# Hybrid encoder layer on eight cores: own tokens first in SyncE's load list, GpSimd's x loads held behind them, and new instruction sequences

## The chip, the cores and the metric

The kernel runs on the 8 cores of one Trainium2 chip, each core with one eighth of the tokens and no exchange between them. The metric is the device time of the slowest core in microseconds, the median of several executions. PE and TensorE mean the same engine here, as do DVE and VectorE, ACT and ScalarE, POOL and GpSimd, SP and SyncE.

## The reference, cut to what matters

```python
h = rms_norm(x, norm1_w)                       # x: 2048 tokens x 1024
z = h @ w_in                                   # one projection, columns split
g_q, g_k, g_v, g_r, g_low, s_q, s_k, s_v = split(z)
o_gla = gla_mixer(...)    # 4 heads, decay from log_sigmoid(g_low @ w2 + b) / 16, state over all earlier tokens
o_swa = swa_sink_mixer(...)  # window of own chunk + previous chunk of 64, sinks, partial rotary by positions
x = x + concat(o_gla, o_swa) @ w_out
x = x + conv_ffn(rms_norm(x, norm2_w), w_up, conv_w, conv_b, w_down)   # D_FF 2816, conv width 3, SiLU gate
return rms_norm(x, final_norm_w)
```

## The kernel before

**Work of a core.** A core owns 256 tokens. It also reads the 128 tokens before them (window keys and the halo of the convolution), so its own block `x_own` is 384 tokens wide, held as 8 blocks of 128 features. All matrix products are done in three passes: each operand is split into a high part in fp32r (written by ACT) and a low part, the remainder (written by DVE), and `three()` (L547 to L549) multiplies high by high, high by low and low by high. So no product can begin before ACT and then DVE have been over its operands.

**The own side.** `rstd` sums the squares of the own tokens over the features on PE (L614, from ACT's `square0` and `square1`, with the ones of `consts`). `h0`/`h_lo0` and `h1`/`h_lo1` form the high and low parts of norm1 times x for the first and second half of the features; they need `params` (which holds norm1). Then the projections `sk sv sq0 sq1 sq2 sq3 k0 ...` follow (chunks `w_0`, `w_1`, ... of a weight stream, 512 KB each, in four slots at first: `w_4` may be loaded only when the product of `w_0`, which is `sk`, has been filled, and so on). `rope` on DVE (L1326 to L1337, 11 kinds of step) makes the angles from `pos` and the constants, `tables` (L1544 to L1562) makes small tables from `consts` and `w2`.

**The prefix.** The state that enters a core's tokens depends on all earlier ones. Each core recomputes it from 14 tiles of 128 earlier tokens, last tile first: `cols_i` and `rows_i` (x with features, and with tokens, on the partitions) are loaded by GpSimd and split; `Ka_i`, `Kb_i` project onto keys and gate inputs with `wkl`; `lowT_i`, `pre_i`, `cum_i` make the decays; `KXa_i` to `KXd_i` accumulate x times decayed key in `kx_ps`. GpSimd computes 1/rms of each tile (L525 to L528).

**The rest.** After the prefix: two state products, output projection, feed-forward over 22 blocks, final norm. That part isn't touched.

**Order.** Each engine follows a list written out in `ORDER` (L121 to L163): `sp` and `loads` are the transfers that SyncE and GpSimd issue at the start, in order, `pe`, `act` and `dve` the work items up to the state products. An engine does its items strictly in that order and waits at each for its semaphores. The bank of `own_ps` that a step of PE uses is its index in the list modulo 2, so a new list may also change which earlier step must have been read out. GpSimd's start is

```python
pool.memset(w2_raw[:], 0.0).then_inc(sem("w2_zero"), 1)
for item in ORDER["loads"]:
    first_load(pool, item)
    if item == "pos":
        pool.memset(nhalf[:], -0.5)
        ...
```

and its later loads (`load_cols`, `load_rows`, tile i into buffer i mod 2) wait until PE has used the tile two before.

Of the kernel before, what the change touches and what calls it, by code (L numbers as in the profile page):

```python
# [119 lines left out]

ORDER = {  # L121
    "sp": """
        wkl0 own0 w_0 own1 w_1 w_2 wkl1 wlow w_3 wkl2 window wkl3 w_4 w_5 w_6 masks w_7
# [4 lines left out]
    "pe": """
        rstd sk sv sq0 rope_sk Ka_0 Kb_0 svT2 rope_sq0 Ka_1 lowT_0 sq1 pre_0 Kb_1 rope_sq1 sq2 lowT_1 cum_0 low
        rope_sq2 pre_1 KXb_0 KXc_0 KXa_0 KXd_0 Ka_2 sq3 cum_1 Kb_2 rope_sq3 KXc_1 KXa_1 score1_0 KXb_1 lowT_2 KXd_1  # L130
        k0 pre_2 Ka_3 Kb_3 k1 cum_2 lowT_3 q1 pre_3 KXb_2 KXa_2 KXc_2 KXd_2 q0 cum_3 score0 Ka_4 svT0 Kb_4 KXb_3
        KXa_3 lowT_4 KXc_3 pre_4 KXd_3 Ka_5 Kb_5 cum_4 v0 v1 KXc_4 lowT_5 KXb_4 score1_1 KXa_4 pre_5 KXd_4 gk Ka_6
        Kb_6 v2 rcol cum_5 v3 KXb_5 KXc_5 lowT_6 KXa_5 svT1 pre_6 KXd_5 vA r0 Ka_7 Kb_7 cum_6 r1 KXa_6 lowT_7 KXc_6
        pre_7 KXb_6 KXd_6 vB r2 Ka_8 cum_7 Kb_8 r3 lowT_8 KXc_7 turn0 pre_8 KXa_7 KXb_7 pv0 KXd_7 turn11 cum_8 Ka_9
# [21 lines left out]
        cum_1 rope_sq3 Kb_2 score1_0 w_7 cols_3 q_first rows_2 w_8 pre_2 glo_2 w_9 Kb_3 k0 cum_2 w_10 k1 pre_3 w_11
        glo_3 q1 cols_4 rows_3 q0 cum_3 lowb rows_4 Kb_4 cols_5 score0 pre_4 glo_4 cum_4 w_12 rows_5 Kb_5 cols_6
        w_13 score1_1 pre_5 norm0 gk glo_5 cum_5 Kb_6 w_14 cols_7 rows_6 pre_6 w_15 glo_6 w_16 cum_6 rows_7 Kb_7 r0
        r1 w_17 norm1 pre_7 cols_8 glo_7 w_18 cum_7 rows_8 Kb_8 r2 cols_9 r3 levels0 pre_8 levels1 glo_8 cum_8 mult
        Kb_9 times0 levels2 cols_10 pre_9 rows_9 glo_9 span0 times1 cum_9 Kb_10 cols_11 levels3 rows_10 pre_10  # L160
        score2_0 glo_10 times2 cum_10 score2_1 Kb_11 span1 cols_12 w_19 pre_11 span2 glo_11 rows_11 span3 cum_11
        norm2 Kb_12 span4 rows_12 cols_13 w_20 pre_12 times3 span5 glo_12 rows_13 Kb_13 cum_12 span6 pre_13 glo_13
        span7 cum_13 span8 w_21 sums w_22 w_23 w_24  # L163
# [1653 lines left out]
```

## Time and profile before

| | us |
|---|---|
| median of 3 runs | 460.62 (460.17 to 462.5) |
| the profiled execution, its own time | 461.03 |
| its span, from the first to the last instruction of its slowest core (core 3) | 459.2 |
| time around the span | 1.8 |
| spans of the eight cores | 450.7 to 459.2 |

| engine of core 3 | busy us | share |
|---|---|---|
| PE | 428.6 | 93% |
| DVE | 347.1 | 76% |
| ACT | 281.9 | 61% |
| POOL | 54.0 | 12% |

The views used are: the span and clock of each core; the busy time of each engine by stretches; the timeline of an engine (start, length, line, operation, and in brackets how long the engine was idle before it and what ended that); the chain that ended last in a window; the transfers (size, time from issue to landing, and bytes per queue: q1 carries SyncE's transfers, q0 GpSimd's); the waits, summed by pair. Times are from the start of the span.

### The profile page before, as it was taken

The numbers are of one execution on the slowest core, as the hardware profiler recorded it, in microseconds if no ns is written. First come the engines' busy times: TensorE is split into PE (matmuls) and PEld (weight loads), VectorE is DVE, ScalarE is ACT, GpSimd is POOL, SyncE is SP. The second block draws the span as 40 slices with busy tenths as digits, with TensorE's granted clock in tenths as the row PEclk, the third lists the DMA queues.
The fourth block names the chain that finished last, engine by engine and source line by source line (L and its number), as shares of the span: only waits on it lengthen the run. The fifth ranks groups of instructions, "written<-read, shape, count | busy, mean of one in ns | idle before, by whom it ended". The sixth has DMA issues, their size and how long they took to land.

```text
span 459.2 us, 8214 instructions; the slowest of 8 cores (450.7 to 459.2 us)
## 1 busy us (share of the span) xinstructions
PE 428.6 (93%) x3146; PEld 396.2 (86%) x3146; DVE 347.1 (76%) x636; ACT 281.9 (61%) x505; POOL 54.0 (12%) x91
## 2 busy tenths in 40 slices
PE   0699999999999998999989999999999999999994
PEld 0399999999999887888868999999999999999992
DVE  0998876859778898975376779888788788788765
ACT  2976657477868778772455566556556556556534
POOL 4023021222121322220001300000000000000001
PEclk9999999999999989997989999999999999999999
DMA  7965245644444412210764745555555555555102
GB/s 220 325 224 166 85 140 181 174 153 138 154 150 153 142 42 93 93 48 0 225 233 143 270 140 183 185 184 183 184 184 183 184 183 186 184 183 185 46 0 91
DMA packets 20006, 71.44 MB, mean 156 GB/s; under 512 B 2275, under 2 KB 2419, under 8 KB 19968
## 3 DMA queue, kind: packets, MB, share of 16 engines
q1 hardware_dynamic: 15408, 54.84, 36.5%
q0 software_dynamic: 4416, 15.82, 10.1%
q8 instruction: 25, 0.41, 0.4%
q10 hardware_dynamic: 144, 0.26, 0.2%
q14 instruction: 13, 0.11, 0.1%
HBM read 69.86 MB, written 1.05 MB: 154 GB/s over the span
## 4 chain that ended last, share of the span: by engine, by line
PE 70%; DVE 11%; DMA 7%; ACT 7%; issue 4%; POOL 1%; SPq 0%; DVEq 0%; ACTq 0%; POOLq 0%
PE kx_ps L547 7%; PE kx_ps L549 7%; PE kx_ps L548 7%; PE own_ps L547 7%; PE own_ps L549 7%; PE own_ps L548 7%; PE a_ps L547 4%; PE a_ps L548 4%; PE a_ps L549 4%; PE r_ps L549 3%; PE r_ps L547 3%; PE r_ps L548 3%; DMA x_rows_raw<-in_x_rows 3%; DMA consts<-in_consts 2%; DMA w_raw<-in_stream 2%
## 5 line engine op out<-in xcount | busy, mean ns | idle before, releaser
L1226 DVE TENSOR_TENSOR w_split<-w_raw,w_split 128x1024 fp32r<-128x1024 f32 x96 | 116.8, 1217 | 10.3 <-ACT w_split L923 9.9
L923 ACT ACTIVATE w_split<-w_raw 128x1024 fp32r<-128x1024 f32 x96 | 100.0, 1046 | 7.9 <-DMA w_raw<-in_stream 7.9
L547 PE MATMUL own_ps<-h_hi,w_split 128*128 128x258 f32 (+1 forms) x320 | 92.2, 288 | 0.2 <-DVE h_lo L1342 0.2
L549 PE MATMUL own_ps<-h_hi,w_split 128*128 128x258 f32 (+1 forms) x320 | 91.2, 285 | 0.0
L548 PE MATMUL own_ps<-h_lo,w_split 128*128 128x258 f32 (+1 forms) x320 | 91.2, 285 | 0.0
L547 PEld LDWEIGHTS own_ps<-h_hi,w_split 128*128 128x128 f32 x320 | 60.4, 189 | 1.4 <-DVE h_lo L1342 0.5
L548 PEld LDWEIGHTS own_ps<-h_lo,w_split 128*128 128x128 f32 x320 | 60.4, 189 | 0.6
L549 PEld LDWEIGHTS own_ps<-h_hi,w_split 128*128 128x128 f32 x320 | 60.2, 188 | 0.0
L1171 ACT ACTIVATE conv_gate<-gate_scaled,params 128x256 f32<-128x256 f32 x22 | 13.2, 602 | 37.4 <-DVE gate_scaled L1621 37.4
L547 PE MATMUL kx_ps<-kd_hi,x_rows_hi 128*128 128x256 f32 x112 | 34.2, 306 | 1.4 <-DVE kd_lo L1293 1.4
L547 PE MATMUL kx_ps<-w_split,gated_hi 128*128 128x512 f32 x88 | 34.7, 395 | 0.5 <-DVE gated_lo L1654 0.5
L548 PE MATMUL kx_ps<-w_split,gated_hi 128*128 128x512 f32 x88 | 34.8, 395 | 0.0
L549 PE MATMUL kx_ps<-w_split,gated_lo 128*128 128x512 f32 x88 | 34.8, 395 | 0.0
L548 PE MATMUL kx_ps<-kd_lo,x_rows_hi 128*128 128x256 f32 x112 | 32.0, 286 | 0.0
L549 PE MATMUL kx_ps<-kd_hi,x_rows_lo 128*128 128x256 f32 x112 | 32.0, 286 | 0.0
L1175 ACT ACTIVATE conv_up<-up_scaled,params 128x256 f32<-128x256 f32 x22 | 13.3, 602 | 28.8 <-DVE up_scaled L1621 28.7
L547 PE MATMUL a_ps<-h_hi,w_split 128*128 128x258 f32 x88 | 25.3, 288 | 0.0
L548 PE MATMUL a_ps<-h_lo,w_split 128*128 128x258 f32 x88 | 25.0, 284 | 0.0
L549 PE MATMUL a_ps<-h_hi,w_split 128*128 128x258 f32 x88 | 24.9, 283 | 0.0
L549 PE MATMUL r_ps<-h_hi,w_split 128*128 128x258 f32 x88 | 24.9, 283 | 0.0
L547 PE MATMUL r_ps<-h_hi,w_split 128*128 128x258 f32 x88 | 24.9, 283 | 0.0
L548 PE MATMUL r_ps<-h_lo,w_split 128*128 128x258 f32 x88 | 24.9, 282 | 0.0
(390 smaller groups left out, 1137.1 us busy)
## 6 DMA issues: line engine op xcount, KB each, us to landing
w_raw<-in_stream SPq DMA_DIRECT2D x96, 512.0 KB, 3.5
x_rows_raw<-in_x_rows POOLq DMA_DIRECT2D x14, 512.0 KB, 4.8
x_cols_raw<-in_x_cols POOLq DMA_DIRECT2D x13, 512.0 KB, 5.4
x_own<-in_x_own SPq DMA_DIRECT2D x2, 768.0 KB, 9.8
wkl_raw<-in_wkl SPq DMA_DIRECT2D x4, 272.0 KB, 21.3
x_cols_raw<-in_x_cols POOLq DMA_DIRECT2D x2, 256.0 KB, 12.5
masks_in<-in_masks SPq DMA_DIRECT2D x1, 512.0 KB, 5.5
final_norm<-in_final_norm_w POOLq DMA_DIRECT2D x1, 512.0 KB, 5.1
```

What stands on the lines that cost most here:

```text
L547: pe.matmul(dst, lhs[0], rhs[0], start=first, stop=False, skip_group_check=check)
L548: pe.matmul(dst, lhs[0], rhs[1], start=False, stop=False, skip_group_check=check)
L549: return pe.matmul(dst, lhs[1], rhs[0], start=False, stop=last, skip_group_check=check)
L923: act.activation(w_parts[slot(n)][0], w_raws[slot(n)][:], ACT.Copy).then_inc(sem("w_hi"), 1)
L1171: act.activation(cg[u][:], zg[u][:, 2:MIX], ACT.Identity, scale=cw[:, 2, c:c + 1], bias=cb[:, c:c + 1]).then_inc(sem("gate_tap"), 1)
L1175: act.activation(cu[u][:], zu[u][:, 2:MIX], ACT.Identity, scale=cw[:, 2, NF + c:NF + c + 1], bias=cb[:, NF + c:NF + c + 1]).then_inc(sem(" ...
L1226: dve.tensor_tensor(lo, w_raws[slot(n)][:], hi.bitcast(F32), ALU.subtract).then_inc(sem("w_lo"), 1)
```

## The change

SyncE's list begins with the first half of the own tokens; parameters and constants move from GpSimd's list to the places behind it, then comes the second own half. The first quarter of `wkl` moves from the head to place 7, `window` to the end, `wkl3` behind `w_4`. GpSimd issues `pos`, then waits until the second own half has landed (`hold`), then issues `w2` and the five x loads; the two halves of `cols0` are swapped. The lists of PE, ACT and DVE are made new throughout; they hold the same items. In DVE's list `tables` moves from the first place to behind `wkl1`, in PE's `Ka_1` and `Kb_1` come earlier, in ACT's `sine` comes behind `rstd`.

```diff
 ORDER = {
     "sp": """
-        wkl0 own0 w_0 own1 w_1 w_2 wkl1 wlow w_3 wkl2 window wkl3 w_4 w_5 w_6 masks w_7
+        own0 params consts own1 w_0 w_1 wkl0 wlow wkl1 w_2 wkl2 w_3 w_4 wkl3 w_5 w_6 masks w_7 window
     """.split(),
     "loads": """
-        params consts w2 pos cols0b cols0a cols1 rows1 rows0
+        pos hold w2 cols0a cols0b cols1 rows1 rows0
     """.split(),
     "pe": """
-        rstd sk sv sq0 rope_sk Ka_0 Kb_0 svT2 rope_sq0 Ka_1 lowT_0 sq1 pre_0 Kb_1 rope_sq1 sq2 lowT_1 cum_0 low
-        rope_sq2 pre_1 KXb_0 KXc_0 KXa_0 KXd_0 Ka_2 sq3 cum_1 Kb_2 rope_sq3 KXc_1 KXa_1 score1_0 KXb_1 lowT_2 KXd_1
+        rstd sk sv sq0 rope_sk Ka_0 Ka_1 Kb_0 Kb_1 lowT_0 rope_sq0 sq1 pre_0 lowT_1 pre_1 rope_sq1 sq2 cum_0 low
+        rope_sq2 KXc_0 Ka_2 KXb_0 KXa_0 KXd_0 cum_1 sq3 rcol Kb_2 svT0 rope_sq3 KXa_1 KXb_1 KXc_1 KXd_1 lowT_2
...
-        turn21 cum_12 lowT_13 span6 pre_13 KXa_12 KXb_12 span7 KXc_12 cum_13 KXd_12 span8 KXb_13 KXa_13 KXc_13
+        turn21 cum_12 lowT_13 span6 pre_13 KXa_12 span7 KXb_12 KXc_12 cum_13 KXd_12 span8 KXb_13 KXc_13 KXa_13
         KXd_13 pv2 S0 S1 intra0 intra1
     "act": """
-        h0 w2 wkl0 square0 w_0 square1 h1 cols_0 w_1 cols_1 w_2 sine rstd sk rows_0 wkl1 wkl2 sq0 wkl3 w_3 w_4 Kb_0
-        svT2 rows_1 lowT_0 sq1 pre_0 w_5 ghi_0 gate_w Kb_1 cols_2 sq2 w_6 cum_0 lowT_1 pre_1 w_7 ghi_1 sq3 cum_1
+        square0 h0 square1 w_0 h1 w_1 rstd gate_w cols_0 w2 wkl0 wkl1 sk w_2 cols_1 sine w_3 wkl2 rows_0 sq0 wkl3
+        w_4 Kb_0 w_5 rows_1 Kb_1 lowT_0 sq1 lowT_1 pre_0 cols_2 ghi_0 pre_1 sq2 cum_0 ghi_1 w_6 sq3 rcol cum_1
...
-        lowT_13 pre_13 ghi_13 cum_13 sums pv2 w_22 w_23 S0 S1 w_24
+        pre_13 ghi_13 cum_13 sums pv2 w_22 S0 S1 w_23 w_24
     "dve": """
-        tables h_lo0 w_0 rope h_lo1 rstd w_1 cols_0 w_2 cols_1 newton sv wkl0 wkl1 sine wkl2 wkl3 rope_sk w_3 Kb_0
-        rows_0 w_4 rope_sq0 pre_0 rope_sq1 glo_0 Kb_1 gate_w cum_0 cols_2 w_5 rope_sq2 low pre_1 w_6 glo_1 rows_1
+        h_lo0 rope w_0 rstd h_lo1 w_1 cols_0 wkl0 newton w_2 cols_1 sv wkl1 tables sine wkl2 wkl3 rope_sk Kb_0 w_3
+        w_4 gate_w Kb_1 rope_sq0 w_5 pre_0 rope_sq1 glo_0 rows_0 pre_1 cum_0 cols_2 rope_sq2 w_6 low glo_1 rows_1
...
@@
             pool.memset(w2_raw[:], 0.0).then_inc(sem("w2_zero"), 1)
             for item in ORDER["loads"]:
-                first_load(pool, item)
+                if item == "hold":
+                    pool.wait_ge(sem("xo_load1"), 16)
+                else:
+                    first_load(pool, item)
                 if item == "pos":
```

## Rows read from the trace of the kernel before

**Rows 1.** Core 3 by stretches: busy PE, PEld, DVE, ACT, POOL; clock; DMA share; GB/s.

```profile
23.10:41.00 17.90, 17.34 (x115) 16.47 (x114) 17.07 (x31) 14.39 (x26) 3.84 (x6) 1.00 0.68 216
41.00:150.00 109.00, 107.86 (x871) 103.98 (x872) 83.55 (x158) 74.17 (x156) 22.53 (x39) 1.00 0.45 145
150.00:231.50 81.50, 75.03 (x599) 65.72 (x597) 61.43 (x125) 53.26 (x108) 14.85 (x23) 0.94 0.29 100
```

**Rows 2.** Chain that ended last in the first 60 us: start, length, what.

```profile
2.00 9.76 DMA consts<-in_consts
11.79 0.63 DVE head_rows L1544 x4
...
40.66 0.24 DVE low_aug L1257
```

**Rows 3.** Transfers of x_own: the first issue, then time to landing (smallest, median, largest).

```profile
1.16 0.41 SPq L450 DMA_DIRECT2D x_own<-in_x_own  x1
...
DMA to landing us min/median/max: 7.1/9.8/12.5
```

**Rows 4.** Packets, MB and share of 16 engines per queue, from 0 to 7, then to 8.3 us.

```profile
q1 hardware_dynamic: 293, 1.09, 65.9%
q0 software_dynamic: 17, 0.06, 4.6%
...
q1 hardware_dynamic: 359, 1.35, 64.2%
```

**Rows 5.** All transfers from 0 to 11.4, then q1 and q0 from 14.6 to 27 us.

```profile
DMA packets 676, 2.50 MB, mean 219 GB/s; under 512 B 96, under 2 KB 112, under 8 KB 676
...
q1 hardware_dynamic: 871, 2.20, 56.4%
q0 software_dynamic: 479, 1.70, 42.9%
```

**Rows 6.** Timeline of ACT at the start.

```profile
9.54 2.13 ACT L1012 ACTIVATE h_hi<-x_own,params 128x384 fp32r<-128x384 f32 x4 [7.52 <-DMA params<-in_params]
13.53 1.47 ACT L1003 ACTIVATE x_own_square<-x_own 128x1536 f32<-128x1536 f32 x1
```

**Rows 7.** Timeline of DVE at the start.

```profile
14.41 2.19 DVE L1342 SCALAR_TENSOR_TENSOR h_lo<-x_own,params,h_hi 128x384 fp32r<-128x384 f32 x4
16.52 1.21 DVE L1226 TENSOR_TENSOR w_split<-w_raw,w_split 128x1024 fp32r<-128x1024 f32 x1
17.66 0.34 DVE L1326 CAST rotated<-positions 128x384 f32<-128x384 int32 x1
...
23.12 2.20 DVE L1342 SCALAR_TENSOR_TENSOR h_lo<-x_own,params,h_hi 128x384 fp32r<-128x384 f32 x4
25.24 0.55 DVE L1300 TENSOR_SCALAR mean_square<-own_ps 128x384 f32<-128x384 f32 x1
...
45.85 0.43 DVE L1267 SCALAR_TENSOR_TENSOR g_rows<-a_ps,g_log 128x256 f32<-128x256 f32 x1 [1.33 <-ACT g_log L972]
...
47.74 0.42 DVE L1276 TENSOR_TENSOR g_lo<-g_rows,g_hi 128x256 fp32r<-128x256 f32 x1
```

**Rows 8.** Timeline of PE at the start.

```profile
15.14 7.94 PE L614 MATMUL own_ps<-x_own_square,consts 128*128 128x384 f32 x16 [15.14 <-ACT x_own_square L1003]
...
41.04 0.36 PE L547 MATMUL own_ps<-h_hi,w_split 128*128 128x258 f32 x1
...
49.25 0.28 PE L547 MATMUL own_ps<-h_hi,w_low_hi 128*50 128x258 f32 x1
```

**Rows 9.** Whole span: loads of 512 KB, median us to landing.

```profile
w_raw<-in_stream SPq DMA_DIRECT2D x96, 512.0 KB, 3.5
...
x_cols_raw<-in_x_cols POOLq DMA_DIRECT2D x13, 512.0 KB, 5.4
```

**Rows 10.** Waits of PE from 41 to 231.6 us: total, times, longest.

```profile
PE kx_ps L806 <- ACT o_square L1147: 2.2, 1, 2.2
PE r_ps L580 <- DVE low_aug L1257: 1.9, 3, 0.9
```

More of the change, by code:

```diff
@@ L130 @@
-        rope_sq2 pre_1 KXb_0 KXc_0 KXa_0 KXd_0 Ka_2 sq3 cum_1 Kb_2 rope_sq3 KXc_1 KXa_1 score1_0 KXb_1 lowT_2 KXd_1
[L131 to L134, printed above, removed]
@@ new lines @@
+        rope_sq2 KXc_0 Ka_2 KXb_0 KXa_0 KXd_0 cum_1 sq3 rcol Kb_2 svT0 rope_sq3 KXa_1 KXb_1 KXc_1 KXd_1 lowT_2
+        score1_0 pre_2 Ka_3 k0 Kb_3 cum_2 k1 lowT_3 KXa_2 pre_3 KXb_2 KXc_2 KXd_2 q0 q1 cum_3 Ka_4 Kb_4 KXa_3 KXc_3
+        lowT_4 KXb_3 pre_4 KXd_3 v0 svT2 Ka_5 score0 Kb_5 cum_4 v1 lowT_5 KXa_4 pre_5 KXb_4 score1_1 KXc_4 KXd_4 gk
+        Ka_6 Kb_6 cum_5 v2 v3 KXc_5 KXb_5 lowT_6 KXa_5 pre_6 KXd_5 r0 Ka_7 Kb_7 cum_6 r1 lowT_7 KXa_6 KXc_6 KXb_6
+        KXd_6 pre_7 turn0 Ka_8 Kb_8 r2 cum_7 r3 lowT_8 svT1 KXb_7 pre_8 KXc_7 vB KXa_7 KXd_7 pv0 Ka_9 cum_8 turn10
@@ L139 @@
+        Kb_9 KXc_8 vA KXa_8 KXb_8 turn11 lowT_9 KXd_8 pre_9 span0 Ka_10 Kb_10 cum_9 pv1 KXc_9 lowT_10 score2_0
+        pre_10 KXb_9 KXa_9 KXd_9 score2_1 Ka_11 cum_10 Kb_11 span1 lowT_11 KXb_10 pre_11 KXc_10 span2 KXa_10 KXd_10
+        span3 cum_11 Ka_12 vC Kb_12 turn20 KXc_11 KXa_11 KXb_11 KXd_11 lowT_12 span4 pre_12 Ka_13 span5 Kb_13
+        turn21 cum_12 lowT_13 span6 pre_13 KXa_12 span7 KXb_12 KXc_12 cum_13 KXd_12 span8 KXb_13 KXc_13 KXa_13
         KXd_13 pv2 S0 S1 intra0 intra1
@@ new lines @@
+        w_4 Kb_0 w_5 rows_1 Kb_1 lowT_0 sq1 lowT_1 pre_0 cols_2 ghi_0 pre_1 sq2 cum_0 ghi_1 w_6 sq3 rcol cum_1
+        rows_2 cols_3 Kb_2 svT0 w_7 lowT_2 pre_2 ghi_2 w_8 rows_3 Kb_3 cum_2 lowT_3 w_9 w_10 pre_3 w_11 cols_4
+        ghi_3 rows_4 cum_3 w_12 Kb_4 cols_5 lowT_4 lowb w_13 pre_4 v0 svT2 ghi_4 rows_5 cols_6 cum_4 Kb_5 w_14 exp0
+        lowT_5 v1 pre_5 ghi_5 gk w_15 cum_5 rows_6 cols_7 Kb_6 v2 lowT_6 w_16 pre_6 ghi_6 diff v3 rows_7 Kb_7 cum_6
+        cols_8 exp1 lowT_7 w_17 pre_7 ghi_7 w_18 turn0 rows_8 cum_7 Kb_8 cols_9 w_19 lowT_8 svT1 pre_8 levels0 vB
@@ L152 @@
+        ghi_8 pv0 cum_8 turn10 rows_9 vA cols_10 Kb_9 turn11 lowT_9 levels1 pre_9 w_20 ghi_9 rows_10 cum_9 Kb_10
+        silu pv1 cols_11 lowT_10 w_21 pre_10 ghi_10 levels2 cum_10 rows_11 Kb_11 cols_12 lowT_11 pre_11 ghi_11 exp2
+        cum_11 levels3 vC rows_12 turn20 Kb_12 cols_13 lowT_12 pre_12 ghi_12 rows_13 Kb_13 turn21 cum_12 lowT_13
+        pre_13 ghi_13 cum_13 sums pv2 w_22 S0 S1 w_23 w_24
     """.split(),
     "dve": """
-        tables h_lo0 w_0 rope h_lo1 rstd w_1 cols_0 w_2 cols_1 newton sv wkl0 wkl1 sine wkl2 wkl3 rope_sk w_3 Kb_0
@@ L155 @@
-        rows_0 w_4 rope_sq0 pre_0 rope_sq1 glo_0 Kb_1 gate_w cum_0 cols_2 w_5 rope_sq2 low pre_1 w_6 glo_1 rows_1
[L156 to L163, printed above, removed]
+        h_lo0 rope w_0 rstd h_lo1 w_1 cols_0 wkl0 newton w_2 cols_1 sv wkl1 tables sine wkl2 wkl3 rope_sk Kb_0 w_3
@@ new lines @@
+        w_4 gate_w Kb_1 rope_sq0 w_5 pre_0 rope_sq1 glo_0 rows_0 pre_1 cum_0 cols_2 rope_sq2 w_6 low glo_1 rows_1
+        cum_1 rope_sq3 Kb_2 cols_3 score1_0 pre_2 glo_2 rows_2 w_7 cum_2 Kb_3 k1 w_8 k0 w_9 pre_3 w_10 rows_3 glo_3
+        cols_4 q0 w_11 cum_3 Kb_4 q1 w_12 rows_4 cols_5 q_first pre_4 glo_4 lowb score0 cols_6 Kb_5 cum_4 rows_5
+        w_13 pre_5 score1_1 glo_5 gk w_14 Kb_6 cum_5 norm0 w_15 cols_7 pre_6 rows_6 glo_6 cum_6 Kb_7 w_16 cols_8 r0
+        r1 norm1 pre_7 rows_7 w_17 w_18 glo_7 rows_8 Kb_8 r2 cum_7 cols_9 r3 levels0 levels1 pre_8 glo_8 times0
@@ L164 @@
+        cum_8 mult Kb_9 cols_10 levels2 levels3 pre_9 span0 glo_9 rows_9 times1 cum_9 Kb_10 w_19 w_20 rows_10
+        score2_0 pre_10 cols_11 glo_10 score2_1 cum_10 Kb_11 span1 rows_11 pre_11 span2 cols_12 glo_11 span3 norm2
+        cum_11 times2 Kb_12 w_21 cols_13 span4 pre_12 glo_12 span5 times3 Kb_13 rows_12 cum_12 span6 rows_13 pre_13
+        glo_13 span7 cum_13 span8 sums w_22 w_23 w_24
     """.split(),
```

10 lines of the change are left out of this document (removed).

## The prediction

> **What bounds the kernel now.** I read the busy time by stretches first [rows 1]: from 41 to 150 us PE is busy 107.86 of 109 us, at the full clock of 2.4 GHz; from 150 to 231.5 it loses 6.5 us (81.5 less 75.03) with the clock at 0.94. PE's work sets the time, and its waits there are small and many [rows 10]. So what a change at the start is worth is how much earlier PE gets through its early list, minus what later waits take back. Next the chain of the first 60 us [rows 2]: after the transfer of `consts`, which lands at 11.76, it stays on DVE down to the step at 40.66. From 11.79 to 40.9 DVE is practically without a gap. So in the start the bound is not PE but DVE, and DVE's start is bound by a transfer. PE begins the squares at 15.14 and is at `sq1` at 41.04 and at `low` at 49.25 [rows 8]; these last two are my marks.
>
> **First part: when do the own tokens land?** `own0` was issued at 1.16 and landed 7.1 us later, at 8.26 [rows 3]. By 8.3 us SyncE's queue had moved 1.35 MB [rows 4], though `wkl0` and `own0` are only 1.07 MB (272 and 768 KB): some 0.3 MB of what is queued behind had gone between. Now `own0` (0.79 MB) is first. With the same 0.3 MB between, the queue has to move 1.09 MB, which it had done at 7.0 us [rows 4]; the issue is 0.4 us earlier, so 6.6 us. The bounds: 7.5, if the head of the list isn't what slows it (the queue is slow at the start for its own reasons, 1.09 MB in 7 us against 2.20 MB in 12.4 us beside a full second queue [rows 4, 5]), and 6.0, if nothing goes between. GpSimd's queue had moved only 0.06 MB by 7.0 us [rows 4]: holding it gives `own0` nothing. It can only help `own1`, which landed 12.5 us after its issue, at 14.6 [rows 3]. Ahead of and in `own1` are now 1.94 MB, with 0.3 MB between and the 0.2 MB of `pos` beside it 2.4 MB; both queues together had moved 2.50 MB at 11.4 us [rows 5]. So `own1` and the hold's end are at about 11 us (bounds 10 and 12.5).
>
> **Second part: DVE's start.** ACT now does `square0` first, 1.47 us, then `h0`, 2.13 us [rows 6]: 6.6 + 3.6 = 10.2 us, the parameters landing meanwhile. Then DVE starts `h_lo0` at once. Before, it started `tables` at 11.79 [rows 2]. The items up to `w_3` and `Kb_0` are the same set in both lists, only in another order (`tables`, 2.6 us from 11.79 to 14.41 [rows 2, 7], is done later, not saved). So, if DVE again has no gap, this set ends 11.79 - 10.2 = 1.6 us earlier, at 39.3 instead of 40.9. I looked for gaps item by item: `h_lo0` to 12.3 (2.19), `rope` to 17.8 (17.66 to 23.12, 5.5), `w_0` to 19.0 (1.21), `rstd` to 19.5 (0.55), `h_lo1` to 21.7 (2.19) [rows 7]. PE's squares for `rstd` take 7.94 us in all [rows 8] and their second half may start after `square1`, at 12.5; even at the whole half of 4 to 5 us they are ready at 17.5, before DVE asks at 19.0. `h1` on ACT comes behind `square1` (12.5) and `w_0` (landed by 13 to 14.5, one more us of ACT) and takes 2.13: ready by 16 to 17.6, asked for at 19.5. No gap of more than some tenths.
>
> **Third part: PE.** The second half of `sk` starts at 21.7 instead of 25.3, where `h_lo1` ended before (23.12 + 2.20 [rows 7]): 3.6 us ahead. That isn't kept: `Kb_0` needs `wkl3` from DVE (about 35 to 36 us), and `sq1` needs `w_3`, at 39.3. There PE is 41.04 - 39.3 = 1.7 us ahead of its mark, and has `Kb_1` done besides. From `sq1` to `low` PE took 8.2 us before [rows 8], now 1.5 us less without `Kb_1`: 46.1, if nothing else is late. What is late next is `cum_0`, which needs DVE's `glo_0`. Before, DVE went from 40.9 to the end of `glo_0` at 48.16 in 7.3 us, with a wait of 1.33 for ACT [rows 7]. In the new list `rows_0` (1.2) falls out of this piece and the wait is covered, `gate_w` with the masks (1.2), `Kb_1` (0.2) and `w_5` (1.2) come in: 7.4 us, to 46.7. With the four short products of `cum_0` PE is at `low` at 47.2: 2.0 us ahead, with `pre_1` done and `svT2` not. I take 2.0 us. With the bounds of `own0` it is 1.1 to 2.6 us; if the planned order hides DVE better than I see, 3.2 (1.7 plus the 1.5 of `Kb_1`).
>
> **Fourth part: what else moves.** The six GpSimd transfers behind the hold are issued from 11 us instead of 2.5 to 6. With a start as slow as the first one (9.76 us from issue to landing for `consts` [rows 2], of which some 4 us before any byte flows [rows 4]) bytes flow from 15 us; 2.15 MB at the queue's earlier rate, 1.70 MB in 12.4 us [rows 5], take 15.7 us: the last, `rows0`, lands at 31. ACT comes to `cols_0` at about 21 (behind `rstd`, which DVE hands over at 19.5), to `cols_1` at 25 (behind `sk`, filled at 23.8, and `w_2`), to `rows_0` at about 31 (behind `sine`, `w_3`, `wkl2`). So that is just covered; cost 0, and 1 us per us once it is later than about 31.5. `wkl3` now waits for the filling of `sk` (about 24) and lands near 30; ACT takes it at 34. `window` behind `w_7` lands before the first score. `w2` is now first used by `tables`, at 30. On SyncE every transfer keeps its size, and nothing is added. The tail of the lists is nearly the same; `S0` no longer waits for `w_23` on ACT, but the 2.2 us that PE waits for ACT's `o_square` [rows 10] hang on later chunks, and stay.
>
> A rule that speaks against the hold: GpSimd's x loads take 5.4 us to landing, SyncE's loads of the same size 3.5 [rows 9], 1.9 us more. The Trainium skill, page SBUF — State Buffer, section Who interferes with whom, says that GpSimd and a VectorE instruction in a two-port mode lock each other out, and that descriptors which GpSimd must write then wait. Before, these descriptors were made while DVE was idle; now they are made inside its longest gapless stretch. The rows go the rule's way without proving it; by it the six transfers would each lose up to that difference, and the sum would be the third rival's 463.6 instead of 458.6.
>
> **The sum.** The profiled execution took 461.03, 1.8 us of it around its span of 459.2; the median of the runs is 460.62. The early lead of 2.0 us gives 459.0 against the profiled time and 458.6 against the median. The later lists are new, and their waits, 6.5 us in the late stretch [rows 1], may come out a little better or worse; I take 0. Predicted: 458.6 us, for this case alone 457.0 to 460.0.
>
> **Rivals.**
> 1. *The new lists take more than the lead out.* The lead grows to 3.2 and the late stretch loses 5 instead of 6.5 us: 460.6 - 3.2 - 1.5 = 455.9. For it: three waits for `low_aug` (1.9 us) [rows 10] and a clock of 0.94 [rows 1], both of which hang on order. Against: the end of the list is nearly as before.
> 2. *The lead is given back.* PE's lead of 2 us is spent waiting for DVE's items, because the new lists want as much DVE work ahead of each product as before and the late stretch is bound by alternation between engines: 460.3. For it: the waits of PE after 41 us are for DVE and ACT, none for PE's own work [rows 10]. Against: from 41 to 150 DVE is busy only 83.55 of 109 us [rows 1] and can follow.
> 3. *The held loads are late: slower.* If the six transfers cost 1.9 us more each [rows 9], one behind another, 11 us come on: `rows0` lands at 36 to 42 instead of 31. From 31.5 on, ACT stands at `rows_0`, with `sq0`, `wkl3` and `Kb_0` queued behind it, and PE at `Kb_0`. At 36.5 it takes 5 us, less the lead: 463.6. Slower by over 0.5% from a landing at 36 on. Against: the rate of the queue while DVE was busy, 1.70 MB in 12.4 us [rows 5], already contains such losses.
> 4. *PE at half clock.* PE is idle from about 17.5 to 19 and again at 21; if the clock falls to 1.2 GHz there, `sk` and `sv` take up to twice as long, and the lead falls to about 0.5: 460.1. For it: the clock did fall in the late stretch, where PE waits [rows 1].
>
> **How the numbers follow.** A measurement of this kernel can tell about 0.5%, 2.3 us, from no change. Forecast 0.46, rival 1 0.20, rival 2 0.16, rival 3 0.11, rival 4 0.07. Faster by over 0.5% (under 458.3) holds a little under half of the forecast, 0.21, and rival 1 whole: 0.41. Slower by over 0.5%: most of rival 3 and a little of rival 2, 0.12. The rest, 0.47, is the same. The range goes from 455.2 (just under rival 1) to 462.0, which leaves out the far side of rival 3 and of rival 1.
>
> **What would show it.** In the profile after: `own0` landed at 6.0 to 7.5 and `own1` at 10 to 12.5; DVE's `h_lo0` at 10.2, `mean_square` at 19.0, the end of `low_aug` and `w_3` at 39.3; PE at `sq1` near 39.4, at `low` near 47.2; `rows0` on the chip by 31; no wait of ACT for a transfer at `cols_0`, `cols_1`, `rows_0` or `wkl3`; PE's loss from 150 us on within 1.5 us of 6.5. The prediction is wrong if DVE has a gap of over a microsecond in the first 40 us (then most likely at `w_0` or `rstd`), if the held loads come after 31.5, or if the lead at `low` is not there any more when the state products begin.

## The result, and the profile after

| | us |
|---|---|
| changed kernel, median of 6 runs | 466.70 (465.32 to 469.67) |
| kernel before, median of 6 runs, three of them taken beside it | 461.12 (459.68 to 462.5) |
| ratio, 95% interval | 1.0113 (1.0084 to 1.0141) |

The change makes the kernel 1.1% slower, 5.6 us; predicted were 458.6 us, with a range up to 462.0. Some executions ran at a lower granted clock on one die or on both, whatever the kernel: they are left out of every time, ratio and mean span below, and of kernels that had no others the cores of the undisturbed die are compared, or the trace alone is read. The profiled execution of the changed kernel took 465.32 us, its slowest core is core 5. First the spans of all cores, since the slowest decides.

```profile
core 0: 462.9 us, clock 0.987
core 1: 457.7 us, clock 0.982
core 2: 460.5 us, clock 0.983
core 3: 455.2 us, clock 0.987
core 4: 457.2 us, clock 0.987
core 5: 463.5 us, clock 0.983
core 6: 457.2 us, clock 0.987
core 7: 462.0 us, clock 0.986
```

Four cores (0, 2, 5, 7) are at 460.5 to 463.5, four at 455.2 to 457.7. Line numbers are 3 higher than before (L550 was L547). Now the start on core 5: ACT (start, length, what, and in brackets how long it had been idle and what ended that).

```profile
5.53 1.48 ACT L1006 ACTIVATE x_own_square<-x_own 128x1536 f32<-128x1536 f32 x1 [3.51 <-DMA x_own<-in_x_own]
6.92 2.12 ACT L1015 ACTIVATE h_hi<-x_own,params 128x384 fp32r<-128x384 f32 x4
14.10 1.49 ACT L1006 ACTIVATE x_own_square<-x_own 128x1536 f32<-128x1536 f32 x1 [5.05 <-DMA x_own<-in_x_own]
...
24.26 0.63 ACT L939 ACTIVATE x_cols_hi<-x_cols_raw 128x512 fp32r<-128x512 f32 x1 [2.10 <-DMA x_cols_raw<-in_x_cols]
25.42 0.63 ACT L939 ACTIVATE x_cols_hi<-x_cols_raw 128x512 fp32r<-128x512 f32 x1 [0.53 <-DMA x_cols_raw<-in_x_cols]
```

The first own half is there at 5.53, a microsecond before the 6.6 of the forecast; the second is used at 14.10, outside the 10 to 12.5 forecast (before, the first half was used at 13.53 [rows 6]). ACT then waits twice for `cols0`. Over the cores `square1` starts at 15.0, 11.0, 14.6, 12.3, 11.8, 14.1, 11.6 and 14.6 us (cores 0 to 7): the four late ones are the four slow cores. DVE on core 5:

```profile
9.08 2.21 DVE L1345 SCALAR_TENSOR_TENSOR h_lo<-x_own,params,h_hi 128x384 fp32r<-128x384 f32 x4 [3.10 <-ACT h_hi L1015]
11.77 0.36 DVE L1329 CAST rotated<-positions 128x384 f32<-128x384 int32 x1 [0.48 <-DMA consts<-in_consts]
...
19.94 0.56 DVE L1303 TENSOR_SCALAR mean_square<-own_ps 128x384 f32<-128x384 f32 x1 [1.03 <-PE own_ps L617]
20.65 2.21 DVE L1345 SCALAR_TENSOR_TENSOR h_lo<-x_own,params,h_hi 128x384 fp32r<-128x384 f32 x4 [0.16 <-DVE mean_square L1303]
...
24.93 0.69 DVE L1248 TENSOR_TENSOR x_cols_lo<-x_cols_raw,x_cols_hi 128x512 fp32r<-128x512 f32 x1 [0.94 <-ACT x_cols_hi L939]
26.09 0.69 DVE L1248 TENSOR_TENSOR x_cols_lo<-x_cols_raw,x_cols_hi 128x512 fp32r<-128x512 f32 x1 [0.47 <-ACT x_cols_hi L939]
```

`h_lo0` started at 9.08, 1.1 us better than forecast, but DVE now has gaps: for the constants, for the squares, and 1.41 us for `cols0`. The squares began only at 11.71, when `consts` had landed. GpSimd and PE on core 5:

```profile
14.37 0.57 POOL L446 DMA_DIRECT2D w_raw<-in_w  x1 [12.18 <-DMA x_own<-in_x_own]
```

```profile
11.71 8.19 PE L617 MATMUL own_ps<-x_own_square,consts 128*128 128x384 f32 x16 [11.71 <-DMA consts<-in_consts]
...
42.79 0.36 PE L550 MATMUL own_ps<-h_hi,w_split 128*128 128x258 f32 x1 [0.41 <-issue]
...
50.73 0.28 PE L550 MATMUL own_ps<-h_hi,w_low_hi 128*50 128x258 f32 x1
```

PE is at `sq1` at 42.79 and at `low` at 50.73, where before it was at 41.04 and 49.25 [rows 8]. Two comparisons by stretches follow. The first is core 5 of the changed kernel (columns as in [rows 1]); the borders are its own `sq1`, 150 us and the sum of the o squares.

```profile
23.10:42.80 19.70, 17.33 (x114) 15.88 (x113) 16.71 (x38) 17.52 (x29) 2.23 (x5) 1.00 0.69 228
42.80:150.00 107.20, 104.25 (x841) 100.64 (x841) 82.35 (x156) 71.21 (x152) 22.50 (x38) 1.00 0.45 149
150.00:236.20 86.20, 77.46 (x617) 67.23 (x618) 63.09 (x128) 55.90 (x113) 12.75 (x24) 0.94 0.28 88
```

PE loses 2.95 us between `sq1` and 150 (1.14 before, on core 3) and 8.74 from 150 on (6.47 before, on core 3 [rows 1]). The second is core 4, where the own half isn't late and PE is at `low` at 48.4 us in both kernels, so that the start is out of the comparison. Kernel before, then changed kernel, from `low` to the sum of the o squares:

```profile
48.40:224.30 175.90, 171.00 (x1401) 158.55 (x1398) 138.49 (x270) 122.41 (x252) 34.99 (x59) 0.99 0.37 130
```

```profile
165.00:175.00 10.00, 7.88 (x51) 6.99 (x52) 8.12 (x13) 7.68 (x11) 1.15 (x2) 0.83 0.04 7
175.00:185.00 10.00, 7.19 (x62) 6.67 (x62) 5.81 (x12) 5.58 (x11) 1.31 (x3) 0.88 0.28 101
185.00:200.00 15.00, 15.00 (x125) 14.16 (x124) 11.39 (x23) 10.74 (x31) 3.37 (x6) 0.85 0.23 76
...
48.40:230.80 182.40, 174.16 (x1403) 161.48 (x1400) 138.32 (x269) 121.31 (x249) 35.27 (x59) 0.97 0.37 124
```

The same 1401 or 1403 matrix instructions take 6.5 us longer: 3.3 us more without PE work (182.40 less 174.16, against 175.90 less 171.00), and 3.2 us more of PE's own time, at a clock of 0.97 instead of 0.99. The rows in between show where the clock falls: in and right behind the stretch 165 to 185, in which PE is without work for 4.9 of 20 us. Core 4 is the shortest of the kernel before, so this pair shows more waiting than the mean of the cores does, which stands further down (1.4 us without PE work, 2.5 us of PE's own time). What it waited for there, on core 4 of the changed kernel:

```profile
165.16 0.39 PE L550 MATMUL kx_ps<-kd_hi,x_rows_hi 128*128 128x256 f32 x1 [1.11 <-DVE kd_lo L1296]
168.02 0.92 PE L725 MATMUL own_ps<-z_sk,z_sq 64*128 64x192 f32 x8 [1.77 <-ACT swa_out L1099]
181.50 0.33 PE L583 MATMUL r_ps<-consts,low_aug 128*128 128x128 f32 x1 [2.81 <-DVE low_aug L1260]
```

The second and the third wait stand on every core of the changed kernel, as 1.75 to 1.77 us for `swa_out` (2.1 on core 2) and 1.34 to 2.81 us for `low_aug`; `swa_out` is waited for on no core of the kernel before. A wait for `low_aug` of 1.00 to 2.35 us at 165 to 170 us stands on six cores of the kernel before as well, though not on core 4; so only the wait for `swa_out` is new. ACT of the changed kernel on core 4 shows what both waits hang on.

```profile
163.69 1.28 ACT L1112 ACT_TABLE_LOAD   x1
164.99 1.07 ACT L1112 ACTIVATE z_r<-z_r 128x1032 f32<-128x1032 f32 x1
166.07 1.28 ACT L1113 ACT_TABLE_LOAD   x1
167.37 0.60 ACT L1099 ACTIVATE swa_out<-own_ps 128x512 f32<-128x512 f32 x1
...
178.75 1.06 ACT L949 ACTIVATE x_rows_hi<-x_rows_raw 128x1024 fp32r<-128x1024 f32 x1 [2.20 <-DMA x_rows_raw<-in_x_rows]
```

`silu` (3.7 us with its two table loads) stands ahead of `pv1`'s `swa_out`, and `score2_0` on PE needs that bank read out. Later ACT waits for `x_rows` of tile 11. That load had been issued late, at 173.39, because GpSimd waits for the KX products of tile 9, which stand behind `score2_0`. In the kernel before, on the same core, it is issued at 169.99, and `silu` stands behind `swa_out`, while that load is on its way:

```profile
165.89 0.60 ACT L1096 ACTIVATE swa_out<-own_ps 128x512 f32<-128x512 f32 x1
...
169.91 1.28 ACT L1109 ACT_TABLE_LOAD   x1
171.21 1.06 ACT L1109 ACTIVATE z_r<-z_r 128x1032 f32<-128x1032 f32 x1
```

The Trainium skill, page ScalarE: Activation LUTs, section What ACT_TABLE_LOAD costs, gives about 1283 ns for the load and a drain of some 1380 ns on top, 2.66 us a switch. The load is 1.28 us here too; the next activation starts 1.30 us after its begin, so these rows show no drain, and the two switches cost 2.6 us, not 5.3.

### The profile page after: what moved, and what is told of

Its sections match the earlier page's. It is cut to its first block, busy times and chain, and to the rows that moved or that the text cites. A ratio compares the mean times of both kernels' runs of the same rounds, so it can differ in the third digit from the quotient of the medians.

```text
span 463.5 us, 8216 instructions; the slowest of 8 cores (455.2 to 463.5 us)
## 1 busy us (share of the span) xinstructions
PE 429.5 (93%) x3146; PEld 395.5 (85%) x3146; DVE 348.6 (75%) x636; ACT 282.7 (61%) x505; POOL 49.3 (11%) x89
## 4 chain that ended last, share of the span: by engine, by line
PE 67%; DMA 7%; DVE 6%; ACT 6%; issue 4%; POOL 1%; SPq 0%; DVEq 0%; ACTq 0%
PE kx_ps L550 7%; PE kx_ps L552 7%; PE kx_ps L551 7%; PE own_ps L550 7%; PE own_ps L552 7%; PE own_ps L551 7%; DMA x_rows_raw<-in_x_rows 6%; PE a_ps L550 4%; PE r_ps L550 4%; PE r_ps L552 3%; PE r_ps L551 3%; PE a_ps L551 3%; PE a_ps L552 3%; DMA w_raw<-in_stream 2%; ACT x_rows_hi L949 1%
## 5 line engine op out<-in xcount | busy, mean ns | idle before, releaser
L550 PE MATMUL own_ps<-h_hi,w_split 128*128 128x258 f32 (+1 forms) x320 | 92.0, 287 | 2.8 <-issue 1.8
L550 PEld LDWEIGHTS own_ps<-h_hi,w_split 128*128 128x128 f32 x320 | 60.4, 189 | 4.4 <-issue 2.5
L550 PE MATMUL kx_ps<-kd_hi,x_rows_hi 128*128 128x256 f32 x112 | 34.1, 305 | 3.8 <-DVE kd_lo L1296 3.8
L550 PE MATMUL kx_ps<-w_split,gated_hi 128*128 128x512 f32 x88 | 34.7, 395 | 0.5 <-DVE gated_lo L1657 0.5
L550 PEld LDWEIGHTS kx_ps<-kd_hi,x_rows_hi 128*128 128x128 f32 x112 | 21.9, 195 | 6.1 <-DVE kd_lo L1296 5.7
L550 PE MATMUL a_ps<-h_hi,w_split 128*128 128x258 f32 x88 | 25.3, 288 | 0.0
L550 PE MATMUL r_ps<-h_hi,w_split 128*128 128x258 f32 x88 | 24.9, 283 | 0.0
```

Source lines behind the costliest of these rows:

```text
L550: pe.matmul(dst, lhs[0], rhs[0], start=first, stop=False, skip_group_check=check)
```

## Experiments

Two theories stood at first. **Theory A**: the late lists cost the time, by the waits above. **Theory B**: the start and what hangs on the late second own half cost it. Each expectation below names its own theories, so a letter does not mean the same in all of them. The kernels were measured in five groups, each group on one chip with the kernel before beside it. Of the second group only cores 0 to 3 are compared, of the third and fifth only the traces are read.

### Transfers alone, lists alone, no hold

```diff
 loads_only:    sp, loads = changed       pe, act, dve = before
 seqs_only:     sp, loads = before        pe, act, dve = changed
 after_nohold:  changed kernel, loads without "hold"
 loads_nohold:  loads_only, loads without "hold"
```

> The new transfer lists with the hold, the engine lists of before. Theory A: within 2 us of before (459 to 463), since the late stretch keeps its old order; ACT and DVE begin with items that need the held w2, so the start may be later by some us, which PE then shows before 41 us. Theory B: 464 us or more, with the loss in the first 50 us.

> The transfer lists of before (no hold), the new lists of PE, ACT and DVE. Theory A (the loss is made by the new engine lists in the late stretch, from 150 us to the state products, where in the changed kernel PE is idle some 3 us longer and its clock is low for some 3 us more): 463 to 468 us, with the late waits of PE (for low_aug, for swa_out) as in the changed kernel. Theory B (the loss is made by the order of the loads and the hold): 460 to 462 us.

> The changed kernel without the hold: GpSimd issues pos, w2 and the five x loads at once. Theory B: faster than the changed kernel by 2 us or more (463 to 465), the second own half landing no later than with the hold because both queues together carry more bytes than SyncE's alone. Theory A with a harmless hold: as the changed kernel, 465 to 468. If the hold does what it is for, it is slower than the changed kernel and its second own half lands 2 us later.

> The new transfer list of SyncE, no hold, the engine lists of before. Own tokens, parameters and constants on SyncE's queue ahead of wkl0. Theory A: as before or a little faster, 458 to 461 us, if the parameters and constants landing earlier let DVE start earlier. Theory B: slower than before by about what the order of the loads costs, 463 or more.

| kernel | median us | ratio, 95% | mean span of the cores |
|---|---|---|---|
| before | 461.27 | | 455.2 |
| loads_only | 468.45 | 1.0161 (1.0139 to 1.0183) | 462.9 |
| seqs_only | 471.21 | 1.0212 (1.0180 to 1.0245) | 463.6 |
| after_nohold | 467.53 | 1.0133 (1.0105 to 1.0161) | 460.1 |
| loads_nohold | 471.03 | 1.0205 (1.0184 to 1.0226) | 465.3 |

Neither half of the change stands by itself. With the old lists ACT's second item, `w2`, is a held load, and on core 3 DVE stands before `w_aug`:

```profile
25.02 0.34 DVE L1564 TENSOR_SCALAR w_tmp<-w_raw,consts 50x256 f32<-50x256 f32 x1 [10.81 <-ACT w_aug L1135]
```

`low` comes at 55.7 to 60.9. From `low` on this kernel takes 176.5 to 182.1 us to the sum of the o squares, 179.5 in the mean of the cores, against 178.5 in the kernel before. With the old transfers the new lists wait for the second own half until 17.74 on core 3, `low` comes at 52.6 to 54.7, and from there they need 176.1 to 187.7 us, 183.3 in the mean. The hold is small: without it `square1` starts at 14.3 us in the mean instead of 13.1, the time is 467.5 instead of 466.7, and the intervals overlap. By their times loads_only and loads_nohold are what theory B said (464 or more, 463 or more) and seqs_only lies above both of its ranges, since a loss at the start that neither kernel has comes on top; after_nohold is as theory A said. These four show that the two starts don't mix, and that the new lists are slower behind `low` whatever the transfers are; they don't show how much of the 5.6 us is which.

### Late lists exchanged

The lists of PE, ACT and DVE are cut at about tile 9 (PE behind 124 items, ACT 128, DVE 116); up to there both kernels have done the same items, so they can be joined.

```diff
 tail_old (2, 3):  changed kernel, but from tile 9 on the old lists
 tail_new (2, 3):  kernel before, but from tile 9 on the new lists
 start_new:        changed kernel up to `low`, then the old lists
```

> The changed kernel (its transfers, hold and lists) up to about tile 9 of the prefix, from there on the lists of before. Theory C (the loss sits in the order of the items from tile 9 on: ScalarE's silu with its two table loads ahead of pv1, and x loads of tile 11 released late): 461 to 463 us, 3 to 4 us under the changed kernel. Theory D (the loss is spread over the new lists, or comes of the start): 465 to 467, as the changed kernel.

> The kernel before up to about tile 9, from there on the new lists. Theory C: 464 to 465 us, 3 to 4 us over before. Theory D: within 1 us of before.

> The new transfers, hold and lists only for the start, up to the item low on TensorE (about 50 us), all that follows in the order of before. If the start as changed is neutral (TensorE at low at 49.8 us in the median core against 49.1 before) and the rest carries the loss, 461 to 463 us. If the start is what loses, it is as slow as the changed kernel.

In this group the spans of cores 0 to 3, as the mean over all runs, were 456.8 us for the kernel before, 456.9 for tail_old, 461.7 for tail_new and 460.7 for start_new. In start_new the seam itself waits, 3.2 us for `low_own_scaled`, a loss that neither parent has; it says nothing about the start. The other two were measured again, twice.

> The changed kernel with the old kernel's PE, ACT and DVE lists from about tile 9 on; everything before it new. Theory A (the late lists are what the change lost): the stretch from `low` to the sum of o squares is about 178.5 us as in the kernel before (changed kernel 182.4), the waits of 1.8 us for swa_out and of 1.4 to 2.8 us for low_aug before 190 us are gone, and the time is 461 to 463.5 us, ratio 1.000 to 1.006. Theory B (the loss is in the start and the middle lists): it stays at 465 to 468 us, ratio 1.008 to 1.016.

> The kernel before with the changed kernel's PE, ACT and DVE lists from about tile 9 on; its transfers, start and middle are old. Theory A (late lists): the stretch from `low` to the sum of o squares is about 182 us instead of 178.8, with the waits for swa_out (1.4 to 1.8 us) and low_aug (2 to 3 us); time 463.5 to 466 us, ratio 1.006 to 1.011. Theory B (start and middle): 460 to 462 us, ratio 0.998 to 1.003.

> The changed kernel with the old lists of PE, ACT and DVE from about tile 9 on, timed against the kernel before on another chip. Theory A (the late lists are what the change lost; the new start and middle are worth nothing either way): 460 to 463.5 us, ratio 0.998 to 1.006; its cores' mean span equals that of the kernel before within 1 us. Theory B (the start has its part, by the cores on which the second own half comes at 14 us): ratio 1.006 to 1.012, and the mean span 2 us or more above.

> The kernel before with the changed kernel's late lists only, timed against the kernel before on another chip. Theory A: mean span of the cores 3 to 5 us above the kernel before, 464 to 467 us, ratio 1.007 to 1.013. Theory B: within 1.5 us of the kernel before.

The second pair has no times; its traces show the waits (cores 0 to 3 of tail_new2 wait 1.4 to 1.8 us for `swa_out` and 1.3 to 2.7 us for `low_aug` near 184 us, those of tail_old2 never for `swa_out`). The third has times (the changed kernel stands beside it from its own chip, with the ratio to the kernel before there):

| kernel | median us | ratio, 95% | mean span |
|---|---|---|---|
| before | 461.09 | | 455.0 |
| tail_old3 | 462.68 | 1.0028 (1.0002 to 1.0055) | 455.2 |
| tail_new3 | 464.97 | 1.0089 (1.0053 to 1.0124) | 458.5 |
| changed kernel | 466.70 | 1.0113 (1.0084 to 1.0141) | 459.3 |

Theory A stands for the larger part. The late lists put into the kernel before cost 3.5 us of mean span, and taken out of the changed one they give 4.1 of its 4.3 us back. By the ratios, which go by the slowest core, they are 0.89% of 1.13%, and 0.28% stay with the new start. The mean span is as before, the slowest core is not. In the profile of tail_old3 the slow cores are those with a late second own half: `square1` starts at 13.6 to 14.3 us on cores 0, 2, 4 and 6 and at 10.6 to 12.5 on the others, and the spans are 456.3 to 462.3 us on the first four and 450.4 to 453.8 on the others. That the rest hangs on this was not tried by itself. The waits move with the late lists. Core 4 of tail_new3:

```profile
171.06 1.65 PE L725 MATMUL own_ps<-z_sk,z_sq 64*128 64x192 f32 x8 [1.76 <-ACT swa_out L1099]
...
183.96 0.33 PE L583 MATMUL r_ps<-consts,low_aug 128*128 128x128 f32 x1 [1.25 <-DVE low_aug L1260]
```

and core 4 of tail_old3, where ACT has `swa_out` at 169.82 ahead of `silu` at 173.85 and PE waits for `low_aug` 0.32 us at tile 11, but 1.52 us at tile 10:

```profile
169.28 0.33 PE L583 MATMUL a_ps<-consts,low_aug 128*128 128x128 f32 x1 [1.52 <-DVE low_aug L1260]
...
182.53 0.33 PE L583 MATMUL r_ps<-consts,low_aug 128*128 128x128 f32 x1 [0.32 <-DVE low_aug L1260]
```

From `low` to the sum of the o squares, mean over the eight cores of each profile:

| | length | PE busy | rest | clock |
|---|---|---|---|---|
| before | 178.5 | 171.2 | 7.4 | 0.990 |
| tail_old3 | 179.1 | 171.5 | 7.6 | 0.989 |
| tail_new3 | 181.6 | 173.0 | 8.6 | 0.979 |
| changed | 182.5 | 173.7 | 8.8 | 0.975 |

Of the 3 to 4 us, 1.2 to 1.4 are time without PE work and 1.9 to 2.5 are the same products at a lower clock. Whoever adds up the waits alone finds less than half.

### Which items of the late lists

```diff
 late_mend:   PE  - pv1 KXc_9 lowT_10 score2_0 pre_10 KXb_9 KXa_9 KXd_9
                  + pv1 KXc_9 lowT_10 pre_10 KXb_9 KXa_9 KXd_9 score2_0
              ACT: silu from ahead of pv1 to behind ghi_10
 mend_lowt:   PE  - span1 lowT_11 KXb_10 pre_11 KXc_10 span2 KXa_10 KXd_10
                  + span1 KXb_10 KXc_10 lowT_11 KXa_10 pre_11 span2 KXd_10
 mend_both:   mend_lowt, and ACT's silu behind pv1
 mend_all:    mend_lowt and late_mend
 tail_old11:  changed kernel, but from tile 11 on the old lists
```

> The changed kernel with two items moved: silu on ScalarE behind ghi_10 instead of ahead of pv1, and score2_0 on TensorE behind KXd_9, so that tile 9's products end and release the x loads of tile 11 earlier. Theory C: the waits of 1.8 us for swa_out and of 1.4 to 2.8 us for low_aug become small, 462 to 464 us. Theory D: 465 to 467.

> The changed kernel with the old lists from tile 11 on only (PE from behind span1, ACT from behind ghi_10, DVE from behind span1): the new order of pv1, silu and the KX products of tiles 9 and 10 stays, the new order of tiles 11 to 13 goes. Theory A1 (the loss arises at tiles 9 and 10, where x_rows' buffer is released late and silu stands ahead of pv1): the waits before 190 us stay and the time is as the changed kernel's, 465 to 468 us. Theory A2 (it arises in the order of tiles 11 to 13): 461 to 464 us.

> The changed kernel with one edit on PE: at tile 11 the product lowT_11 stands behind KXb_10 and KXc_10, as in the kernel before, instead of ahead of them. Theory E (lowT_11 is asked for before x_rows_11 has landed, and two KX products of about 1.5 us each could cover it): the wait of 1.1 to 2.8 us for low_aug near 181 us falls below 0.7, the time is 1 to 2.5 us below the changed kernel's 466.7: ratio 1.006 to 1.010. Rival F (the tile's whole round is bound by the load of x_rows and what hangs on it, so that the wait appears one item later): waits of the same sum elsewhere by 200 us, time 466 to 468, ratio 1.010 to 1.014.

> mend_lowt and one edit on ACT: silu, with its two table loads 3.6 us, stands behind pv1 instead of ahead of it. Theory E: the waits for swa_out (1.8) and low_aug (to 2.8) near 168 and 181 us are both gone or halved, time 462.5 to 465 us, ratio 1.002 to 1.008. Rival F: only the place changes; ratio 1.010 to 1.014.

> mend_lowt with silu behind ghi_10 on ACT and score2_0 behind KXd_9 on PE, so that tiles 9 to 11 stand nearly as in the kernel before while the lists from tile 12 on and DVE's list stay new. Theory E: as mend_both or up to 1 us faster, 462 to 465 us, ratio 1.001 to 1.008. Rival G (DVE's new late order sets the stretch, since it has not been touched in any of these edits): ratio 1.008 to 1.013, with waits for DVE's prob, kd_lo or low_aug of the same sum as in the changed kernel.

late_mend: mean span of cores 0 to 3 459.6 (before 456.8, tail_new 461.7 in the same group). The wait for `swa_out` is gone; at that place PE waits 1.18 us for DVE's `prob`, and 2.4 us for `low_aug` at tile 11, which theory C wanted small as well. Of the others there are only traces. tail_old11 still has, on cores 0 and 2, 1.76 and 1.77 us for `swa_out`; the waits of tiles 9 and 10 do not hang on the order of tiles 11 to 13. In mend_lowt the wait for `low_aug` near 181 us is gone on cores 0, 1 and 3; core 2 still has 1.93 us. mend_both, core 0, has no wait for `swa_out` any more, but this at nearly the same place:

```profile
170.15 0.40 PE L587 MATMUL a_ps<-w_aug,low_augT 128*128 128x256 f32 x1 [2.56 <-ACT low_augT L967]
```

`silu` moved from ahead of `swa_out` to ahead of `low_augT`, and the wait moved with it: here rival F has the waits right. In mend_all neither wait is left on cores 0 to 3; 1.18 us for `prob` and 1.04 us for `kd_lo` have come. From `low` to the sum of the o squares, means over cores 0 to 3, one profile each:

| | length | PE busy | rest | clock |
|---|---|---|---|---|
| tail_old2 | 179.7 | 171.6 | 8.1 | 0.99 |
| mend_all | 181.5 | 173.2 | 8.3 | 0.98 |
| mend_both | 183.2 | 175.4 | 7.9 | 0.96 |
| mend_lowt | 183.6 | 176.1 | 7.5 | 0.96 |
| tail_new2 | 183.5 | 174.6 | 8.9 | 0.97 |

The time without PE work falls with each mend to about that of the old lists or below it, but the length does not follow: what is left is PE's own time, at a lower clock. Whether the lists or the chip lowered it, these profiles can't tell. mend_all comes half of the way back, though its four cores lie between 177.8 and 183.4 us. So the late lists as a whole are shown to cost the time; that it is `silu`, `score2_0` and `lowT_11` is read from the waits and not shown by a time. That the rest hangs on DVE's new list (rival G) was not tried.

### The start

```diff
 two_queues:  tail_old, and  sp    own0 own1 w_0 w_1 ...
                             loads params consts pos w2 cols0a ...   (no hold)
 own1_first:  tail_old, and  sp    own0 params own1 consts w_0 w_1 ...
```

> The changed kernel with the old late lists and no hold; SyncE's list begins own0, own1, and the parameters, constants and positions go back to GpSimd's queue as its first three. Theory C (SyncE's queue alone carries fewer bytes than both together, and the constants stand between the own halves): the second own half lands on every core by about 11 us, the constants by about 9, `low` comes at 47 to 48.5 us on all cores instead of 48 to 51, and the time is 458.5 to 460.5 us, ratio 0.994 to 0.999. Rival (the second own half comes late for another reason, or the x loads then collide with it): `low` at 49 to 51 us on some cores, time 461 to 464 us.

> The changed kernel with the old late lists, and in SyncE's list the constants moved behind the second own half (own0, params, own1, consts); the hold stays. The constants are 0.27 MB: at the 176 GB/s of SyncE's queue alone the second half lands about 1.5 us earlier, the constants where own1 landed. Theory D (own1 sets the start): `low` 0.5 to 1.5 us earlier than with the list of the change, time 459.5 to 461.5. Rival (the squares, which need the constants, then come later, and DVE waits for the mean square instead): `low` equal or up to 1 us later, time 461 to 463.5.

two_queues has the second own half early on every core: `square1` at 11.25 to 12.5 us, with no late core. `low` comes at 49.6 to 52.4 all the same, later than in tail_old3 (48.0 to 51.6), since the parameters and constants on GpSimd's queue are now what is late. Core 0:

```profile
9.22 2.13 ACT L1015 ACTIVATE h_hi<-x_own,params 128x384 fp32r<-128x384 f32 x4 [2.15 <-DMA params<-in_params]
```

```profile
11.54 2.93 PE L617 MATMUL own_ps<-x_own_square,consts 128*128 128x384 f32 x4 [11.54 <-DMA consts<-in_consts]
```

Theory C was half right, and its rival describes the end. own1_first was timed: 461.65 us, ratio 0.9999 (0.9972 to 1.0027). `square1` comes at 10.2 to 14.7, 0.6 us earlier in the mean than in tail_old3 (12.3 against 12.9), the squares start at 11.2 to 15.5 instead of 8.8 to 11.5, and `low` is at 49.9 in the mean (49.8). So one wait takes the place of the other, as its rival said, and the median lies in the rival's range, 0.15 us outside that of theory D. (The 176 GB/s in its expectation is what both queues moved, not SyncE's alone.) The intervals of own1_first and tail_old3 overlap. own1_first is the fastest of the variants of the changed kernel that have a time, and as fast as the kernel before, not faster. Nothing tried beats both.

## Why the prediction was wrong, by its steps

**Own tokens.** `own0` was predicted at 6.6 (6.0 to 7.5), and `square0` starts at 5.3 to 6.8: right on half of the cores, a microsecond too careful on the others. `own1` at 11 (10 to 12.5) holds on cores 1, 3, 4 and 6 and fails on 0, 2, 5 and 7 (14.1 to 15.0). The step reckoned with the bytes that two queues had moved, 2.50 MB at 11.4 us on core 3 [rows 5], although the change stops one of them. On core 5 of the changed kernel, from 0 to 12 us:

```profile
DMA packets 635, 2.11 MB, mean 176 GB/s; under 512 B 70, under 2 KB 198, under 8 KB 635
## 3 DMA queue, kind: packets, MB, share of 16 engines
q1 hardware_dynamic: 571, 1.92, 65.9%
q0 software_dynamic: 64, 0.20, 16.3%
```

2.11 MB against the 2.4 MB that I wanted by 11. It isn't the stopped queue alone: core 3 moved 2.56 MB in the same time, and after_nohold, without the hold, has `square1` at 12.2 to 16.3. The step looked at core 3 alone, while the time is that of the slowest core. The late cores are one of each pair of neighbours: of 0 and 1, of 2 and 3, of 4 and 5, of 6 and 7. Which of the two it is changes from profile to profile (0, 2, 5, 7 here, 0, 2, 4, 6 in tail_old3). From 0 to 12 us the late ones of the changed kernel move 164 to 181 GB/s and their neighbours 213 to 238, while the DMA engines of both are busy 78 to 83% of the time. In two_queues, where the two own halves stand next to each other at the head of SyncE's list, all cores move 215 to 224 GB/s and none is late; that it has no hold is not the reason, for after_nohold has none either and does have late cores. What two neighbours share there, and why one wins, stays open.

**DVE's start.** `h_lo0` at 10.2 was 8.9 to 10.4. `mean_square` at 19.0 was 18.1 to 20.3. From there on the step said no gap of more than some tenths, and that failed even where the own half was early: core 3, with `mean_square` at 19.11, has gaps of 0.16, 0.41, 0.15 and 0.60 us, for `x_cols_hi` and `wkl_hi` among others, and ends `w_3` at 40.7, not 39.3. PE there is at `sq1` at 40.86 (39.4) and at `low` at 48.8 (47.2), 0.45 us ahead of before instead of 2.0. From `sq1` to `low` it took 7.9 us, forecast 7.8. On the cores with a late `own1` the lead is negative: `low` at 50.7 to 53.2. Core by core the median went from 49.1 to 49.8.

**PE at half clock** (rival 4) occurred where it was looked for on one core, core 3: PE is idle for 2.32 us up to 19.24, and then the clock falls, to 0.86 in the mean from 12 to 24 us (second row).

```profile
19.24 0.44 PE L550 MATMUL own_ps<-h_hi,w_split 128*128 128x384 f32 x1 [2.32 <-DVE w_split L1229]
```

```profile
12.00:24.00 12.00, 9.68 (x31) 7.12 (x30) 11.22 (x22) 8.11 (x12) 3.33 (x6) 0.86 0.98 310
```

It did not set the lead there, for cores 4 and 6, with an early `own1` and a clock of 1.00, are at `low` at 48.36 and 48.57 and have no lead either (48.38 and 48.44 before). Later the clock fell on three of the cores with a late `own1` (0, 2 and 7). From 30 to 40 us, on core 0 of the changed kernel:

```profile
30.00:40.00 10.00, 6.64 (x39) 6.40 (x40) 9.27 (x26) 9.91 (x15) 0.45 (x2) 0.83 0.38 133
```

PE has no work for 3.4 of 10 us there and a clock of 0.83; before, the same core is busy for all 10 at 1.00. `low` on these three is at 50.8 to 53.2.

**The held loads** were to be covered, with no wait of ACT. ACT waited 2.10 and 0.53 us at `cols_0` on core 5, and 0.7 to 3.9 and 0.4 to 0.9 us on all eight (first and second wait). The third rival had this wait, though at `rows_0` and at 36 us. The step's transfers went out from 14.37, not 11, into full engines:

```profile
12.00:24.00 12.00, 11.07 (x34) 7.26 (x34) 10.43 (x19) 7.01 (x10) 3.23 (x6) 1.00 0.99 312
```

The DMA engines were 99% busy at 312 GB/s. The rule of the Trainium skill that the forecast weighed (page SBUF — State Buffer, section Who interferes with whom: descriptors that GpSimd writes wait for VectorE) isn't needed for the delay, since full engines can explain it; no run here separates the two.

**The late lists** were the step that failed in size: taken as 0, within 1.5 us, with the words that the end of the list is nearly as before. That is so for the set of items, and for neither the place of `silu` nor that of `score2_0` and `lowT_11`. The new late lists cost 3.5 us of mean span in the kernel before. The forecast had weighed that stretch by PE's loss alone and left its clock out of the sum, but more came from the clock than from waiting: 2.5 and 1.4 us of the 4.0. Core 5's loss from 150 us on was 8.74, where 6.5 within 1.5 was forecast.

**The sum** by what was measured, as mean over the cores: at `low` 50.2 instead of 49.1, +1.1 where -2.0 was forecast; from `low` to the o squares 182.5 instead of 178.5, +4.0 where 0 was. Together 5.1; the mean spans in the two profiles differ by 5.3 (459.5 and 454.2), and the medians of the runs by 5.6. No rival had it: the second put waits behind 41 us, but only as many as the lead is worth, and none put a net loss into the late lists.

## What to carry to other kernels

A list made anew is a change at every place where two items have swapped, also where the set of items is the same. Go through the swaps next to a long item (here `silu` with its table loads) and next to the product that releases a load's buffer: that is where the new waits stood here, though mending those places alone did not bring the old length back.

Where PE's work sets the time, a wait can cost more than its length, because the clock may fall behind it. From the means here, 1.2 to 1.4 us of waits that came with 1.9 to 2.5 us of slower products, the estimate is two to three times the wait.

A forecast made from one core needs a look at the others when the time is that of the slowest. And holding a queue to speed up another one gave the first own half nothing (`square0` at 6.1 us in the mean with the hold, 6.2 without) and the second about 1.1 us.
